# Rebuilding both ends of a 32-expert loop inside a two-block transformer kernel

## What was changed

It does seven things.

- The second tile of expert 0's down weights is loaded as soon as the cross-attention queries are done, and the first once the output projection is done; the split attention output moves to two free arena blocks, so that the slot is free. Two tables (c2 and dec) are loaded during the cross attention.
- Expert 0's gate and up weights keep the ring's order of slots, and no longer wait behind one another.
- The last expert's down weights go to two of the gate and up slots (last_ring), in two pieces and a last half tile. The norm's gain and bias rows (rows_3) are loaded after them.
- On TensorE the router logits come ahead of a modulation product, and the gate and up product of expert 0 ahead of the transposed gates.
- The four bias products move from expert 0 to the last expert's gate and up product; the accumulator starts as ALPHA times the input, and the bias is added to it later.
- The last two experts' down products, gate transposes and scatters are interleaved, the last one in other PSUM banks.
- The norm behind the loop is done for one half of the tokens after the other, with its squares and transposes.

```diff
@@ -385,6 +386,12 @@
         down_ring = [ring[RING + k][:, :, :].rearrange("p c n -> p (c n)").rearrange("p (k n) -> p k n", k=4)
                      for k in range(2)]
 
+        last_slots = [plan.tiles[N1 + RING - 1 - k].slot for k in range(2)]
+        last_ring = [ring[s][:, :, :].rearrange("p c n -> p (c n)").rearrange("p (k n) -> p k n", k=4)
+                     for s in last_slots]
+        last_of = {plan.tiles[n].slot: n for n in range(N1)}
...
@@ -547,7 +555,7 @@
         s_conv = split("conv", conv, x_high[:, :, :], x_low[:, :, :])
         s_m = split("mix", m_sum, split_big(2), split_big(7))
         s_x1 = split("x1", x1T, x_high[:, :, :], x_low[:, :, :], True)
-        s_attn = split("attn", attn, x_high[:, :, :], x_low[:, :, :])
+        s_attn = split("attn", attn, split_big(2), split_big(3))
         s_h = [split("h0", big(6), x_high[:, :, :], x_low[:, :, :], True)]
         s_attn2 = split("attn2", attn2, x_high[:, :, :], x_low[:, :, :])
...
@@ -617,6 +625,16 @@
                     else:
                         sp.dma_start(ring[t.slot][:, 0:kc, at_col:at_col + w.shape[1]],
                                      w.rearrange("(k p) n -> p k n", p=P)).then_inc(loaded[t.slot], 16)
+            def gu_tile(e, k, slot):
+                src = a["w_gu"][0][e, 2 * P * k:2 * P * (k + 1), :]
+                sp.dma_start(gu_ring[slot], src.rearrange("(p k) n -> p k n", p=P)).then_inc(mloaded[slot], 16)
+            def down_rows(e, k):
+                return a["w_down"][0][e, 4 * P * k:4 * P * (k + 1), :].rearrange("(p k) n -> p k n", p=P)
+            def down_tile(e, k):
+                sp.dma_start(down_ring[k], down_rows(e, k)).then_inc(mloaded[RING + k], 16)
 
             load_tile(plan.tiles[0])
...
@@ -629,62 +647,53 @@
                 if t.n == xv[1].units[0].tile.n:
                     sp.wait_ge(sem("mixed"), 12)
                     sp.dma_start(rows_1, rows[:, 0:2 * D]).then_inc(sem("rows_in"), 16)
+                if t.n == xq[1].units[0].tile.n + 1:
+                    sp.wait_ge(sem("conv_step"), TAPS_A * DC)
+                    sp.wait_ge(sem("cvb_step"), TAPS_B * DC)
+                    sp.dma_start(c2[:, 0:NC2], consts2).then_inc(sem("c2_in"), 16)
+                    sp.dma_start(dec, decay.rearrange("p (h t) -> p h t", h=RH)).then_inc(sem("c2_in"), 16)
                 if t.n == xo[1].units[0].tile.n:
                     sp.wait_ge(sem("x_scores"), XHEADS)
                     sp.dma_start(rows_2, rows[:, 2 * D:4 * D]).then_inc(sem("rows_in"), 16)
                 load_tile(t)
-            def gu_tile(e, k):
-                src = a["w_gu"][0][e, 2 * P * k:2 * P * (k + 1), :]
-                sp.dma_start(gu_ring[k], src.rearrange("(p k) n -> p k n", p=P)).then_inc(mloaded[k], 16)
-            def down_tile(e, k):
-                src = a["w_down"][0][e, 4 * P * k:4 * P * (k + 1), :]
-                sp.dma_start(down_ring[k], src.rearrange("(p k) n -> p k n", p=P)).then_inc(mloaded[4 + k], 16)
-            final = {n % RING: n for n in range(N1)}
-            for k in sorted(final, key=final.get) + list(range(RING, ERING)):
-                if final.get(k) == xo[0].units[0].tile.n:
+                if t.n == xo[1].units[0].tile.n:
+                    sp.wait_ge(sem("mm_done"), xq[1].units[1].done)
+                    down_tile(0, 1)
+            for k, slot in enumerate(first_slots):
+                if last_of[slot] == xo[0].units[0].tile.n:
 
                     sp.wait_ge(sem("x_split"), s_attn[2])
                     sp.dma_start(rw, a["router_w"][0].rearrange("(k p) e -> p k e", p=P)).then_inc(sem("router_in"), 16)
                     sp.dma_start(bdown[0:NEXP, :], a["b_down"][0]).then_inc(sem("router_in"), 16)
-                if k < RING:
-                    for name, value in plan.tiles[final[k]].freed:
-                        sp.wait_ge(sem(name), value)
-                else:
-                    sp.wait_ge(sem("mm_done"), PRODUCTS1)
-                if k < RING:
-                    gu_tile(0, k)
-                else:
-                    down_tile(0, k - RING)
-            sp.wait_ge(sem("h_tok"), 2)
-            sp.dma_start(rows_3, rows[:, 4 * D:6 * D]).then_inc(sem("rows_in"), 16)
-            sp.dma_start(c2[:, 0:NC2], consts2).then_inc(sem("c2_in"), 16)
-            sp.dma_start(dec, decay.rearrange("p (h t) -> p h t", h=RH)).then_inc(sem("c2_in"), 16)
+                for name, value in plan.tiles[last_of[slot]].freed:
+                    sp.wait_ge(sem(name), value)
+                gu_tile(0, k, slot)
+                if last_of[slot] == xo[1].units[0].tile.n:
+                    sp.wait_ge(sem("mm_done"), xo[1].units[1].done)
+                    down_tile(0, 0)
             sp.wait_ge(sem("rounds_ready"), 1)
-            n = sp.value_load(nrounds[0:1, 0:1], min_val=1, max_val=T // CAP)
-            for k in range(RING):
+            for k in first_slots:
                 sp.wait_ge(m_tile[k], 1)
-                gu_tile(1, k)
+                gu_tile(1, k, k)
             rest = sp.value_load(nrounds[0:1, 1:2], min_val=NEXP - 2, max_val=T // CAP * NEXP - 2)
             with sp.Fori(0, rest) as e:
                 for k in range(RING):
                     sp.wait_ge(m_tile[k], e + 2)
-                    gu_tile((e + 2) % NEXP, k)
+                    gu_tile((e + 2) % NEXP, k, k)
                 for k in range(2):
                     sp.wait_ge(m_tile[RING + k], e + 1)
                     down_tile((e + 1) % NEXP, k)
-            for k in range(2):
-                sp.wait_ge(m_tile[RING + k], rest + 1)
-                down_tile(NEXP - 1, k)
+            for k, slot in enumerate(last_slots):
+                sp.wait_ge(m_tile[slot], rest + 2)
+                part = 4 - 2 * k
+                sp.dma_start(last_ring[k][:, 0:part, :], down_rows(NEXP - 1, k)[:, 0:part, :]).then_inc(mloaded[slot], 16)
+            sp.dma_start(last_ring[1][:, 2:4, :], down_rows(NEXP - 1, 1)[:, 2:4, :]).then_inc(sem("last_rows"), 16)
+            sp.dma_start(rows_3, rows[:, 4 * D:6 * D]).then_inc(sem("rows_in"), 16)
             for t in plan.tiles[N1:]:
                 if t.n < N1 + RING:
 
-                    sp.wait_ge(m_tile[t.slot], n * NEXP)
+                    sp.wait_ge(m_tile[t.slot], rest + (3 if t.slot in last_slots else 2))
                 if t.n == down[1][0].units[0].tile.n:
                     sp.wait_ge(sem("ret_split"), RH)
                     sp.dma_start(row_end, rows[:, 6 * D:7 * D]).then_inc(sem("rows_in"), 16)
...
@@ -931,29 +940,35 @@
             token(xo[1], s_attn)
             ada_product(10)
             turn(t_2)
-            ada_reduce(10)
-            ada_product(11)
-            wait_evac_all(pe, [turn_2])
-            pe.wait_ge(sem("router_in"), 32)
-            for i in range(TT):
+            def logits(i):
+                for g in turn_2.groups[2 * i:2 * i + 2]:
+                    wait_evac(pe, g)
                 for k in range(DC):
                     mm = pe.matmul(bank[5][:, i * NEXP:(i + 1) * NEXP], x2T[:, k, i * P:(i + 1) * P], rw[:, k, :],
                                    start=k == 0, stop=k == DC - 1)
-            mm.then_inc(sem("r_logits"), 1)
-            ada_reduce(11)
+                return mm
+            pe.wait_ge(sem("router_in"), 32)
+            logits(0)
+            logits(1).then_inc(sem("r_logits"), 1)
+            ada_product(11)
             pe.wait_ge(sem("r_mask"), 1)
-            pe.wait_ge(sem("ada_taken"), 12)
-            pe.matmul(bank[6][:, 0:NEXP], k1("before"), mask[:, 0, :], start=True, stop=True)
-            pe.matmul(bank[6][:, NEXP:2 * NEXP], ones[:, :], mask[:, 0, :], start=True, stop=False)
-            pe.matmul(bank[6][:, NEXP:2 * NEXP], k1("before"), mask[:, 1, :], start=False, stop=True)
-            pe.matmul(bank[6][:, 2 * NEXP:3 * NEXP], ones[:, :], mask[:, 0, :], start=True, stop=False)
-            pe.matmul(bank[6][:, 2 * NEXP:3 * NEXP], ones[:, :], mask[:, 1, :], start=False,
+            pe.matmul(bank[3][:, 0:NEXP], k1("before"), mask[:, 0, :], start=True, stop=True)
+            pe.matmul(bank[3][:, NEXP:2 * NEXP], ones[:, :], mask[:, 0, :], start=True, stop=False)
+            pe.matmul(bank[3][:, NEXP:2 * NEXP], k1("before"), mask[:, 1, :], start=False,
                       stop=True).then_inc(sem("r_pos"), 1)
-            def gather(it):
+            pe.matmul(bank[2][:, 0:NEXP], ones[:, :], mask[:, 0, :], start=True, stop=False)
+            pe.matmul(bank[2][:, 0:NEXP], ones[:, :], mask[:, 1, :], start=False, stop=True).then_inc(sem("r_totals"), 1)
+            def gather(it, first=False):
...
@@ -1004,6 +1020,21 @@
                             mm = pe.matmul(bank[7][64 * o:64 * o + 64, :], actT[:, k, :],
                                            down_ring[t][:, j, 512 * o:512 * o + 512], start=k == 0, stop=k == DC - 1)
                     mm.then_inc(m_tile[RING + t], 1)
+            def down_last(e, t):
+                s = last_slots[t]
```

(218 more changed lines are left out.)

1 line of the change is left out of this document (removed).

## The program it belongs to

```python
def moe_sublayer(h, router_w, router_b, w_gu, b_gu, w_down, b_down):
    logits = hf @ router_w + router_b
    top_logits, top_idx = lax.top_k(logits, 4)
    gates = softmax(top_logits)
    # for each expert e, on its tokens xb:
    act = clamped_swiglu(xb @ w_gu[e] + b_gu[e])
    yb = act @ w_down[e] + b_down[e]
    # acc[tok] += yb * gate
...
ff = moe_sublayer(x, ...)
x = layer_norm(DEEPNORM_ALPHA * x + ff, ln3_g, ln3_b)   # end of the first block
...
h = modulate(rms_norm(x, norm_gains[0, 0]), shift_m, scale_m)   # start of the second
qkv = h @ w_qkv
```

## Where the time went without the edit

| what | before |
| --- | --- |
| median of 3 runs | 2241.39 us (2236.85 to 2241.85) |
| the profiled execution | 2237.83 us, span 2236.1 us |
| TensorE busy | 2088.7 us (93%) |
| VectorE busy | 1027.2 us (46%) |
| ScalarE busy | 687.5 us (31%) |
| moved from HBM | 650.40 MB, 291 GB/s over the span |
| chain that ended last | PE 63%, DMA 30%, DVE 3%, ACT 2%, issue 1% |
| slices 10 to 25 of 40 (503 to 1398 us), DMA share | 9 tenths or more |

### Profiler output for the unedited kernel

The page is one execution under the profiler, slowest core; times in us unless marked ns, Lnnn a source line. Parts: engine busy times, 40 slices in busy tenths (PEclk is TensorE's granted clock), DMA queues, the critical chain, the costliest instruction groups (busy, mean ns, idle before and its releaser), DMA issues.

```text
span 2236.1 us, 30412 instructions
## 1 busy us (share of the span) xinstructions
PE 2088.7 (93%) x12502; PEld 1403.0 (63%) x12502; DVE 1027.2 (46%) x1605; ACT 687.5 (31%) x887; POOL 0.6 (0%) x6
## 2 busy tenths in 40 slices
PE   7999998999999999999999998699899999999998
PEld 7999986863333333333333333396699889888996
DVE  5999846342222222222222222464645557456554
ACT  4334544421111111111111110353633343545333
POOL 0000000000000000000000000000000000000000
PEclk9999998989999999999999999899999999999999
DMA  9555667589999999999999999646567555354552
GB/s 315 181 185 184 216 226 269 189 329 410 428 429 429 428 430 428 428 429 428 430 428 428 430 428 428 267 166 251 186 209 244 177 181 188 122 180 133 178 181 83
DMA packets 181929, 652.77 MB, mean 292 GB/s; under 512 B 6704, under 2 KB 70192, under 8 KB 156880
## 3 DMA queue, kind: packets, MB, share of 16 engines
q1 hardware_dynamic: 181840, 651.47, 74.3%
HBM read 650.40 MB, written 1.05 MB: 291 GB/s over the span
## 4 chain that ended last, share of the span: by engine, by line
PE 63%; DMA 30%; DVE 3%; ACT 2%; issue 1%; SPq 0%; DVEq 0%; ACTq 0%
PE bank L741 31%; DMA ring<-w_down 30%; PE bank L762 13%; PE pair L1004 6%; PE bank L977 4%; PE bank L809 1%; PE pair L809 1%; PE pair L958 1%; DVE ring_low L1864 1%; ACT arena L1398 1%; PE bank L732 1%; DMA ring<-w_xv 1%; DMA ring<-w_in 0%; PE bank L817 0%; PE pair L785 0%
## 5 line engine op out<-in xcount | busy, mean ns | idle before, releaser
L1864 DVE TENSOR_TENSOR ring_low<-ring,w_high 128x2048 fp32r<-128x2048 f32 x180 | 407.0, 2266 | 312.6 <-ACT w_high L1329 311.4
L741 PE MATMUL bank<-x_high,w_high 128*128 128x256 f32 x1760 | 502.8, 286 | 17.0 <-DVE ring_low L1864 16.7
L741 PE MATMUL bank<-x_low,w_high 128*128 128x256 f32 x1760 | 498.7, 283 | 0.0
L741 PE MATMUL bank<-x_high,ring_low 128*128 128x256 f32 x1760 | 498.7, 283 | 0.0
L977 PE MATMUL bank<-ring,arena 128*64 128x512 f32 x2048 | 458.5, 596 | 17.9 <-DMA ring<-w_gu 17.2
L1329 ACT ACTIVATE w_high<-ring 128x2048 fp32r<-128x2048 f32 x180 | 339.7, 1891 | 254.4 <-PE bank L741 107.1
L741 PEld LDWEIGHTS bank<-x_high,w_high 128*128 128x128 f32 x1760 | 338.5, 192 | 24.9 <-issue 24.3
L977 PEld LDWEIGHTS bank<-ring,arena 128*64 128x64 f32 x2048 | 142.3, 137 | 324.0 <-issue 269.5
L2274 DVE TENSOR_TENSOR arena<-bank,par 128x512 f32<-128x512 f32 x64 | 44.0, 687 | 648.4 <-PE bank L987 648.4
L741 PEld LDWEIGHTS bank<-x_low,w_high 128*128 128x128 f32 x1760 | 338.5, 192 | 1.0 <-issue 1.0
L741 PEld LDWEIGHTS bank<-x_high,ring_low 128*128 128x128 f32 x1760 | 338.5, 192 | 0.0
(11 more groups left out here) (306 smaller groups left out, 1862.2 us busy)
## 6 DMA issues: line engine op xcount, KB each, us to landing
ring<-w_gu SPq DMA_DIRECT2D x128, 2048.0 KB, 24.9
ring<-w_down SPq DMA_DIRECT2D x64, 2048.0 KB, 25.4
ring<-ada_w SPq DMA_DIRECT2D x24, 2048.0 KB, 9.1
ring<-ffn_w_gate_up SPq DMA_DIRECT2D x44, 1024.0 KB, 7.7
ring<-ret_w_in SPq DMA_DIRECT2D x12, 2048.0 KB, 7.7
ring<-w_in SPq DMA_DIRECT2D x10, 2048.0 KB, 7.8
ring<-w_in SPq DMA_DIRECT2D x16, 1024.0 KB, 10.1
ring<-ffn_w_down SPq DMA_DIRECT2D x8, 2048.0 KB, 7.9
```

The lines of the kernel that those rows point to most:

```text
L741: mm = pe.matmul(acc_bank[:, ch * T:(ch + 1) * T], w[:, k, ch * P:(ch + 1) * P], xs[:, kk, :], start=kk + ch + n == 0, stop=kk == b.kc - 1 ...
L1864: V.tensor_tensor(low_part(u), raw_part(u), high_part(u).bitcast(F32), ALU.subtract).then_inc(sem("w_low"), 1)
```

## Expected

The prediction took the weight stream to bound most of the expert loop. It summed 13 us from the last experts and 2 from the norm to 15 us saved, 2226.5 us, with 2219 to 2236 in 8 of 10.

## Timing with the edit

New time over old: 0.9976, so close to no change.

Over seven runs each, the changed kernel takes 2234.98 us (2233.56 to 2235.82) and the kernel before 2241.39 us (2236.51 to 2242.72). The ratio is 0.9976, with a 95% interval of 0.9964 to 0.9987: 6.4 us by the medians. The forecast was 2226.5 us.

A forecast was written before the change was run, and what follows sets the result against it.

The forecast's parts named there:

- That the stream runs without a hole from expert 1 on: Expert loop: from 497 us, 31 experts land at 29.36 us each plus about 2 us, last tile in at about 1409.
- That the bound is the weight stream, at 29.36 us an expert: Most of the expert loop: bound by its weight stream, six equal 2 MB tiles per expert at 4.89 us each.
- The start: Before expert 1's first tile: earlier logits and a shorter way to expert 0's product save about 1 us; stream starts at 497.
- That loads put into idle time mostly turn into idle stream time, and take nothing from the rest: Expert 0's down tiles and the tables, loaded early, take nothing from the stream but mostly become idle DMA before 497 us.
- the way to a slower kernel: Cross attention: moved loads (about 5.5 MB, 13 us) delay needed tiles and new waits stall the tail: 2249 us; slower: 0.02.
- The last experts: Loop's tail: some 24 us of TensorE work after about 1390, last down product ends near 1415 instead of 1427.9, 13 us saved.
- The norm in two halves: 2 to 3 us: Last down product to first attention product, 21.9 us before: halving the norm by tokens should save 2 to 3 us.
- That nothing is given back behind the loop: Behind the norm, DMA stands idle while TensorE is full, so none of the 15 us saved is lost again.

## Looking back

### Why the prediction was wrong, and what was right in it

The main cause of the measured outcome: by the traces the change won some 3.6 us at the head and 6.9 us in the last experts, lost 1.7 us in the norm behind them, and lost 6 to 8 us of weight stream in between, because expert 1's tiles were loaded in the order of slots 1, 2, 3, 0 and used in the order 0, 1, 2, 3. With every expert in one order the kernel took 2228.25 us instead of 2234.98. So the gain came out at 6.4 us by the medians (0.9976, 0.9964 to 0.9987), and not at the forecast 15.

- **That the stream runs without a hole from expert 1 on (failed).** The prediction took 31 experts at 29.36 us each from 497 us and allowed nothing for holes. The diff told of the orders, and I did not compare the order in which slots are filled with that in which they are used. TensorE stood idle for 8.45 us, and 7.8 us of stream were lost at 510 to 530. The size fits: by the prediction's own count, 178 tiles of 4.89 us behind a first landing at 499 us, expert 29's second down product starts at about 1370. It started at 1377.91 in the changed kernel and at 1369.97 with one order throughout. In that kernel the last down product ended at 1414.15, where the prediction had about 1415.
- **That the bound is the weight stream, at 29.36 us an expert (right).** In the loop the chain after the change has the same 25.4 us of load and 3.65 to 3.67 us of product per expert.
- **The start (right in direction, small by 2.6 us).** The prediction gave 1 us to the reordering around the router. Expert 0's product started 3.6 us earlier, and the first of expert 1's tiles was asked for at 494.9 us, where the prediction started the stream at 497.
- **That loads put into idle time mostly turn into idle stream time, and take nothing from the rest (failed in part).** With the two down tiles asked for last again, the kernel took 2238.22 us, 3.2 us more, and in the traces expert 29's second down product came 3.5 to 5.8 us later. A hole of 3.4 us did open at 490 to 500, but it is smaller than the 9.8 us of load moved. That the loads held up the cross attention, the way to a slower kernel, is not seen at that size: the product behind the first attention output started at 447.8 us instead of 444.9, and about 1.6 us of this is one product at a lower clock (3.59 us where 1.99 is usual). In the two kernels with the bias products ahead of the loop, which have the same early loads, it started at 444.7 and 444.8 us, so the loads held up nothing that these traces show. The 2249 us of that way was given as a whole and not added up from terms, so it can't be judged term by term.
- **The last experts (right in size, one term left out).** The prediction had 45 us from expert 29's second down tile to the end of the last down product (1370 to 1415). It was 46.0 us, and 44.3 with one order of slots; before the change it was 52.9. The list of TensorE's work left out the four bias products, which the change had moved there. They came to 4.35 us, and the half product behind them to 9.63 us instead of 7.02, at a granted clock of 0.72. But the weights were right behind: with the bias ahead of the loop the last down product ended only 1.3 us earlier and the time was 2235.95 us.
- **The norm in two halves: 2 to 3 us (failed).** From the last down product to the first attention product it was 21.9 us before and 22.3 after. VectorE finished its first half early, but ScalarE did the squares of both halves before it took out the first half's transposes, and then a 1.8 us rounding of weights stood in the way. With that rounding moved behind both halves the stretch was 20.5 us. TensorE's transposes, one group of 6.54 us before, also fell apart into two of 3.78 us with a pause between them, and the granted clock at 1445 to 1450 was 0.60 where it had been 0.76, so that the first set of attention products took 4.41 us instead of 3.10. Counted to the second set, the stretch was 25.0 us before, 26.7 after, and 25.1 with the rounding moved. That the split transposes kept the clock low is read from these rows and was not tried by itself.
- **That nothing is given back behind the loop (right from the second set of attention products on).** From the second set of attention products to the end it was 783.2 us before (2236.1 - 1452.9) and 783.5 after (2234.0 - 1450.5). The 1.3 us of the first set, at the lower clock, were given back.

One thing stays open. The medians differ by 6.4 us and the profiled executions by 2.0, since that of before was a fast one and that of the changed kernel the slowest of seven. Before's 23 further runs lay between 2236.94 and 2243.21 us, with mean granted clocks from 0.986 in the fastest to 0.982 in the slowest; the changed kernel's seven lay within 2.3 us. Whether the change made a lower clock rarer was not tried.

### What to carry to other kernels

Where a ring of buffers is handed from one stage to another, write down the order of slots in which the last user frees them, the order in which they are filled, and the order in which the next user takes them. If fill and use differ by a rotation, the first product waits for the last of the loads, and no load can be asked for meanwhile; with four 2 MB tiles this cost 6.7 us here. Loads moved into idle time are not worth all that they carry: two tiles that take 9.8 us left a hole of 3.4 us, and asking for them late cost 3.2 us by the medians. Work that is free at one end of a loop for slack may be on the path at the other: the four bias products cost 1.3 us at the tail, and moving them to the head cost 6.2 us once the head was tight. Where work is cut into halves to start the next stage earlier, look at the clock of that stage's first products too.

### What the runs showed of the hardware

The same 122.7 us of work in the feed-forward part takes 3 us longer in some traces, though no edit touches it. These are lines of the chains of waits: first of the changed kernel, then of the one with ScalarE's rounding moved.

```profile
1917.26 5.46 PE bank L771 x24
2039.96 8.64 PE bank L750 x72
```

```profile
1912.50 5.46 PE bank L771 x24
2038.17 8.63 PE bank L750 x72
```

It is 122.7 us between the two in the first and 125.7 in the second. The seven traces fall into two groups: 122.6 to 122.7 us in four (before, after, one order of slots with and without the bias ahead of the loop), and 125.6 to 125.7 in three (the changed kernel with only the bias ahead of the loop, with the rounding moved, with the down tiles last). In all seven TensorE has the same pause some 80 us in (busy for 5.14 of 10 us). In the 10 us behind it the granted clock is 0.92 to 0.94 in the four and 0.77 in the three, and these have a second dip, to 0.83, some 30 us later. The windows of the two kernels around 2000 us show a lower granted clock beside a pause of TensorE, 0.83 in the first kernel and 0.66 and again 0.83 in the second. The columns are TensorE's alone (busy us, granted clock, DMA share, GB/s); the first fence is of the changed kernel, the second of the one with ScalarE's rounding moved.

```profile
2000.00:2010.00 10.00, 5.14 (x15) 0.83 0.64 210
```

```profile
1990.00:2000.00 10.00, 6.13 (x24) 1.00 0.57 186
2000.00:2010.00 10.00, 9.01 (x27) 0.66 0.17 56
...
2030.00:2040.00 10.00, 7.74 (x53) 0.83 0.34 113
```

The Trainium skill, page "TensorE: Matmul & The Clock Gate", Part 1 on the HAM clock gate, gives this clock an idle state of 1.2 GHz and a busy state of 2.4 GHz, and says that it is set by how busy TensorE has been recently. The traces agree: in the kernel with the down tiles asked for last, the granted clock is 0.50 at 510 to 520 us, where TensorE was busy for 0.36 of 10 us, and 1.00 at 530 to 540, where it was busy throughout; I read values between as the mean of both within a window. What was unexpected is that such dips go with 3 us of difference in one stretch between traces, about half of the 6.4 us that this change moved. Each kernel has one trace, so that the same happens between executions of one kernel is likely and not shown.
